# Step sizes of the state-space mixer as split products inside the projection, and expert tokens rounded in two halves

## The chip, the cores and the metric

The kernel runs on one core of a Trainium2 chip. The metric is the device time of one execution in microseconds. The time before is 2126.52 us, the median of three runs (2124.62 to 2127.43).

## The reference, cut to what matters

A backbone of two layers works on 256 context tokens and 256 latent tokens of width 1024, batch 1, in fp32. Layer 0 is grouped-query attention and a dense SwiGLU; layer 1 is a bidirectional Mamba-2 mixer and a mixture of eight SwiGLU experts of which each token takes two. The change touches the step sizes dt of the Mamba-2 mixer and the inputs of the experts.

```python
def project(a):                                   # a: normed, modulated tokens
    zxbcdt = a @ w_in                             # 1024 x (2048 + 3072 + 64)
    z, xbc, dt = jnp.split(zxbcdt, [SSD_D_INNER, SSD_D_INNER + SSD_CONV_CH], axis=-1)
    xbc = jax.nn.silu(_dwconv_centred(xbc, conv_w, conv_b))
...
    dt_f = jax.nn.softplus(dt[..., :SSD_N_HEADS] + dt_bias_f.astype(f32))
    dt_b = jax.nn.softplus(dt[..., SSD_N_HEADS:] + dt_bias_b.astype(f32))
...
# scan: dA = cumsum(dt * A), decays exp(dA), inputs x * dt
...
for e in range(N_EXPERTS):
    out = out + gates[..., e:e + 1] * _swiglu(x, w_gate[e], w_up[e], w_down[e])
```

## The kernel before, in words

Every engine has its own program, written out by hand in the order in which it is to run; semaphores tie them together. TensorE (PE) multiplies into eight PSUM banks, four for VectorE ("v") and four for ScalarE ("a"), taken in turn by counters v0 and a0 of each stage. VectorE is DVE, ScalarE is ACT, GpSimd is POOL; SyncE (SP) issues the loads of weights.

**Split products.** Large products are not done in fp32. Each operand is rounded by ScalarE to a one-pass format (the hi part, an fp32r tile), VectorE subtracts it from the original (the lo part), and TensorE adds three products, hi x hi, hi x lo, lo x hi. The helper `three` at the lines 2027 to 2029 issues them for the eight slices k of the contraction.

**The second layer's start.** After the dense channel mixer TensorE forms the modulation's columns and gates (`mod_columns`, `mod_gates`), then transposes the normed tokens (`norm_pe(2)`, line 2013). VectorE and ScalarE turn these by scale and shift into aT, eight slices of 128 x 512 (lines 1193 and 1195, 754 and 756). `at_ready(2)` holds TensorE until all are there. Then come 64 fp32 products with `w_dt` (line 2242), in four groups q, each of which signals `dt_used`; they read aT. ScalarE rounds aT in four pieces to a_hi (line 961), VectorE subtracts in four pieces into a_lo (line 1561). As a_lo lies where aT lies, each piece waits until TensorE has used aT (`dt_used`).

**The projection.** The 24 blocks ct (counted from 0) of 128 channels of x, B and C follow, 24 products of 512 columns each for the first 20 blocks, 256 for the last four. A block of the weights is in s_raw, rounded to s_hi by ScalarE (`round_scan`, line 949), with its remainder s_lo by VectorE (`rest_scan`, line 1540), two blocks to a tile. ScalarE copies a finished block to raw (line 996), VectorE convolves it (lines 1609 to 1612), ScalarE applies SiLU (line 979), TensorE transposes it three blocks later (`channels`, line 2251), and VectorE copies that out (line 1593).

**The step sizes.** Before the first convolution, VectorE adds the bias to dt (line 1563) and works out softplus (lines 1569 to 1584) with one Exp of ScalarE (line 971) between; the result is da. After it GpSimd prepares masks ld (line 676). TensorE first needs da behind the last block.

**The experts.** Each job j of a loop handles 128 tokens of an expert. TensorE gathers the tokens (`fetch`, two calls, at L1967), ScalarE scales and shifts them into xe (line 1075), rounds all of xe to xe_hi (`round_tokens`, line 1081), VectorE subtracts to xe_lo (`rest_tokens`, line 1835), and TensorE starts the gate product with `xlo_ready`. The order within a job is the list MSEQ of gate (G), up (U), transpose (T), down (D) items; the fetches X of the next job stand before its last three items. The weights' rounding is at line 1059 (m_hi), their remainder at line 1745 (m_lo).

## Time and profile before

| | |
|---|---|
| median of three runs | 2126.52 us |
| the profiled execution | 2126.86 us |
| its span, first to last instruction | 2124.9 us |
| TensorE (PE) busy | 2029.0 us, 95% |
| VectorE (DVE) busy | 1571.6 us, 74% |
| ScalarE (ACT) busy | 1103.1 us, 52% |
| GpSimd (POOL) busy | 110.3 us, 5% |
| mean granted clock of TensorE | 0.98 |

Busy time is that of one profiled execution. Matmuls are pipelined: one of 512 columns is listed with 0.39 us, and the next starts 0.23 us later. A number in brackets behind a row of the timeline is idle time of that engine just before, with what ended it.

### The profile page before, as it was taken

What the parts mean: (1) busy time and instruction counts of PE and PEld (TensorE: products, weight loads), DVE (VectorE), ACT (ScalarE), POOL (GpSimd) and SP (SyncE); (2) the same over time, 40 slices, a digit from 0 to 9 for tenths busy, and PEclk for the clock granted to TensorE, in tenths of its full rate; (3) what the DMA queues carried; (4) which work ended last, traced back from release to release, by engine and by line L of the source; (5) the groups of instructions that cost most, each with busy time, mean ns of one, the idle gap of its engine ahead of it and who ended that gap; (6) DMA issues with size and microseconds to landing.
All of it is one profiled execution on the core that took longest, in us unless ns stands there. A gap on an engine that the chain in (4) does not pass through costs nothing.

```text
span 2124.9 us, 27555 instructions
## 1 busy us (share of the span) xinstructions
PE 2029.0 (95%) x10098; PEld 1639.4 (77%) x10098; DVE 1571.6 (74%) x1519; ACT 1103.1 (52%) x1131; POOL 110.3 (5%) x77
## 2 busy tenths in 40 slices
PE   5999899999999999989888999999999999999997
PEld 4766678888888888857647888888888888888886
DVE  3675476666765686669637888888888879798898
ACT  3463422222222433422216777776877777687775
POOL 0001000000004100024200000000000000000100
PEclk9999999999999999999998999999999999999999
DMA  9362354344542123412046999999999999999994
GB/s 341 120 230 90 119 179 172 125 147 169 178 138 80 60 80 95 144 60 80 32 176 216 376 349 378 345 381 372 351 376 352 373 347 379 364 363 377 353 394 193
DMA packets 238187, 501.96 MB, mean 236 GB/s; under 512 B 10584, under 2 KB 51976, under 8 KB 238120
## 3 DMA queue, kind: packets, MB, share of 16 engines
q1 hardware_dynamic: 231976, 490.46, 64.3%
q0 software_dynamic: 1904, 5.89, 0.8%
q10 hardware_dynamic: 4240, 4.70, 0.6%
q8 instruction: 44, 0.72, 0.1%
q14 instruction: 23, 0.19, 0.0%
HBM read 494.71 MB, written 6.31 MB: 236 GB/s over the span
## 4 chain that ended last, share of the span: by engine, by line
PE 86%; DVE 8%; issue 2%; ACT 2%; DMA 1%; SPq 0%; ACTq 0%; DVEq 0%
PE PS L2448 13%; PE PS L2452 13%; PE PS L2451 13%; PE PS L2027 11%; PE PS L2029 11%; PE PS L2028 11%; PE PS L1967 3%; PE PS L2396 3%; DVE m_lo L1745 1%; PE PS L2491 1%; PE PS L2121 1%; DMA w_raw<-in_attn_w_qkv 1%; PE PS L2333 1%; PE PS L1980 1%; PE PS L2374 1%
## 5 line engine op out<-in xcount | busy, mean ns | idle before, releaser
L1745 DVE TENSOR_TENSOR m_lo<-m_raw,m_hi 128x2048 fp32r<-128x2048 f32 x336 | 751.3, 2287 | 139.9 <-ACT m_hi L1059 139.0
L1059 ACT ACTIVATE m_hi<-m_raw 128x2048 fp32r<-128x2048 f32 x336 | 621.6, 1908 | 67.1 <-DMA m_raw<-in_moe_w_gate 41.7
L2448 PE MATMUL PS<-m_hi,xe_hi 128*128 128x512 f32 x896 | 351.5, 392 | 9.8 <-DVE m_lo L1745 5.8
L2451 PE MATMUL PS<-m_lo,xe_hi 128*128 128x512 f32 x896 | 349.6, 390 | 0.0
L2452 PE MATMUL PS<-m_hi,xe_lo 128*128 128x512 f32 x896 | 349.6, 390 | 0.0
L2448 PEld LDWEIGHTS PS<-m_hi,xe_hi 128*128 128x128 f32 x896 | 168.7, 188 | 48.3 <-DVE m_lo L1745 9.0
L2452 PEld LDWEIGHTS PS<-m_hi,xe_lo 128*128 128x128 f32 x896 | 168.7, 188 | 35.4
L2451 PEld LDWEIGHTS PS<-m_lo,xe_hi 128*128 128x128 f32 x896 | 168.8, 188 | 34.5
L2448 PE MATMUL PS<-m_hi,hT_hi 128*128 128x512 f32 x448 | 179.3, 400 | 0.0
L2027 PE MATMUL PS<-a_hi,f_hi 128*128 128x512 f32 x448 | 175.3, 391 | 1.7 <-DVE a_lo L1408 1.7
L2452 PE MATMUL PS<-m_hi,hT_lo 128*128 128x512 f32 x448 | 174.9, 391 | 0.0
L2451 PE MATMUL PS<-m_lo,hT_hi 128*128 128x512 f32 x448 | 174.4, 389 | 0.0
L2029 PE MATMUL PS<-a_hi,f_lo 128*128 128x512 f32 x448 | 174.4, 389 | 0.0
L2028 PE MATMUL PS<-a_lo,f_hi 128*128 128x512 f32 x448 | 174.3, 389 | 0.0
L1403 DVE TENSOR_TENSOR f_lo<-f_raw,f_hi 128x2048 fp32r<-128x2048 f32 x42 | 100.3, 2394 | 71.7 <-ACT f_hi L891 71.7
L891 ACT ACTIVATE f_hi<-f_raw 128x2048 fp32r<-128x2048 f32 x42 | 80.0, 1910 | 108.9 <-DMA f_raw<-in_ffn_w_gate 69.7
L900 ACT ACTIVATE h_hi<-slab 128x512 fp32r<-128x512 f32 x28 | 17.7, 632 | 173.6 <-DVE slab L1423 173.6
L2027 PEld LDWEIGHTS PS<-a_hi,f_hi 128*128 128x128 f32 x448 | 84.1, 188 | 21.0 <-issue 2.4
L2452 PEld LDWEIGHTS PS<-m_hi,hT_lo 128*128 128x128 f32 x448 | 84.1, 188 | 18.4
L2029 PEld LDWEIGHTS PS<-a_hi,f_lo 128*128 128x128 f32 x448 | 84.1, 188 | 17.7
L2028 PEld LDWEIGHTS PS<-a_lo,f_hi 128*128 128x128 f32 x448 | 84.1, 188 | 17.2
L2451 PEld LDWEIGHTS PS<-m_lo,hT_hi 128*128 128x128 f32 x448 | 84.3, 188 | 16.2
(344 smaller groups left out, 3171.5 us busy)
## 6 DMA issues: line engine op xcount, KB each, us to landing
m_raw<-in_moe_w_gate SPq DMA_DIRECT2D x112, 1024.0 KB, 5.3
m_raw<-in_moe_w_up SPq DMA_DIRECT2D x112, 1024.0 KB, 5.5
m_raw<-in_moe_w_down SPq DMA_DIRECT2D x112, 1024.0 KB, 5.2
slab<-in_w_mod SPq DMA_DIRECT2D x19, 2048.0 KB, 9.8
s_raw<-in_ssd_w_in SPq DMA_DIRECT2D x20, 1024.0 KB, 5.3
f_raw<-in_ffn_w_gate SPq DMA_DIRECT2D x14, 1024.0 KB, 5.1
f_raw<-in_ffn_w_up SPq DMA_DIRECT2D x14, 1024.0 KB, 5.1
f_raw<-in_ffn_w_down SPq DMA_DIRECT2D x14, 1024.0 KB, 4.9
```

What stands on the lines that cost most here:

```text
L891: nc.scalar.activation(f_hi[:, slot, :], f_raw[:, slot, :], ACT.Copy).then_inc(fhi_ready, 1)
L1059: nc.scalar.activation(m_hi[:, v % HS_, :], m_raw[:, v % RS, :], ACT.Copy).then_inc(moe_hi, 1)
L1403: nc.vector.tensor_tensor(f_lo[:, slot, :], f_raw[:, slot, :], f_hi[:, slot, :].bitcast(F32), ALU.subtract)\
L1745: nc.vector.tensor_tensor(m_lo[:, v % RS, :], m_raw[:, v % RS, :], m_hi[:, v % HS_, :].bitcast(F32), ALU.subtract)\
L1967: last = nc.tensor.matmul(bank, a, b, start=(i == 0), stop=(i == len(pairs) - 1))
L2027: nc.tensor.matmul(bank, ah, bh, start=(start and i_ == 0), stop=False)
L2028: nc.tensor.matmul(bank, ah, bl, start=False, stop=False)
L2029: last = nc.tensor.matmul(bank, al, bh, start=False, stop=(stop and i_ == len(pairs) - 1))
L2396: last = nc.tensor.matmul(bank, gT[tt][:, 4 * u + k, :], w[:, k, hf * N:hf * N + N], start=(u == 0 and k == 0), stop=(u == nu - 1 and k == 3))
L2448: ins = nc.tensor.matmul(bank, hi, w_hi, start=start, stop=False)
L2451: nc.tensor.matmul(bank, hi, w_lo, start=False, stop=False)
L2452: return nc.tensor.matmul(bank, lo, w_hi, start=False, stop=stop)
```

## The change

**The step sizes.** The 64 fp32 products go, with `at_ready(2)` and `dt_used`. ScalarE rounds w_dt to w_dt_hi (in modb), VectorE subtracts to w_dt_lo (in place of w_dt). TensorE does 24 split products with w_dt as the stationary side, so that the result is 64 rows by 512 tokens, after block 1 of the projection. ScalarE copies it to dT, TensorE transposes it in four pieces after block 2. VectorE's arithmetic goes into three parts at the blocks 2, 3 and 4, and ScalarE's Exp to block 3.

**The experts' tokens.** The rounding to xe_hi and the subtraction to xe_lo are done for four slices at a time, each half behind its fetch, and the first half of the gate product waits for the first half alone.

```diff
--- before.py
+++ after.py
@@ -99,6 +99,7 @@
         alog_b = sb("alog_b", [P, 2 * SH])
         rout = sb("rout", [P, KD, NE])
         w_dt = sb("w_dt", [P, KD, 2 * SH])
+        w_dt_lo = nc.alloc_sbuf_tensor_at("w_dt_lo", [P, KD, 2 * SH], F32R, offset=nc.sbuf_base - 4 * KD * 2 * SH)
...
@@ -113,6 +114,9 @@
...+
+        w_dt_hi = nc.alloc_sbuf_tensor_at("w_dt_hi", [P, KD, 2 * SH], F32R, offset=modb_at + 4 * D)
+        dT = modb[0:2 * SH, 1, N:2 * N]
 
...
@@ -378,7 +382,7 @@
...
-                              ("dt", 1, 0), ("xbc", NXB, NCT), ("dec", 0, 1), ("z", 0, LT * INNER // N),
+                              ("dt", 2, 0), ("xbc", NXB, NCT), ("dec", 0, 1), ("z", 0, LT * INNER // N),
@@ -950,6 +954,9 @@
 
             def beside_root():
                 modb_copies()
+                act.wait_ge(modu_added, FC)
+                act.wait_ge(params_in, 16 * 9)
+                nc.scalar.activation(w_dt_hi[:, :, :], w_dt[:, :, :], ACT.Copy).then_inc(wdthi_ready, 1)
 
                 act.wait_ge(v_full, v0["mod1"])
                 round_scan(0)
@@ -965,10 +972,11 @@
             round_scan(2)
 
 
-            act.wait_ge(params_in, 16 * 9)
             nc.scalar.activation(alog_b[:, :], alog_b[:, :], ACT.Exp).then_inc(alog_ready, 1)
-            act.wait_ge(sp_in, 1)
-            nc.scalar.activation(sp_u, sp_a, ACT.Exp).then_inc(sp_exp, 1)
+
+            def step_sizes():
+                act.wait_ge(sp_in, 1)
+                nc.scalar.activation(sp_u, sp_a, ACT.Exp).then_inc(sp_exp, 1)
 
@@ -988,6 +996,14 @@
                 g = a0["xbc"] + ct
                 if ct >= 1:
                     silu_conv(ct - 1)
+                if ct == 2:
+
+                    act.wait_ge(v_full, v0["dt"] + 1)
+                    nc.scalar.activation(dT, v_bank(v0["dt"])[0:2 * SH, :], ACT.Copy).then_inc(v_free, 1)
+                    act.wait_ge(v_free, v0["dt"] + 1)
+                    act.sem_inc(dT_ready, 1)
+                if ct == 3:
+                    step_sizes()
                 act.wait_ge(a_full, g + 1)
                 if ct >= 2:
 
@@ -1076,9 +1092,9 @@
                                                scale=gcol[:, 1, k, 0:1], bias=modc[:, 24 + k, 0:1])
                 ins.then_inc(ma_free, 1)
 
-            def round_tokens(free):
+            def round_tokens(i, free):
                 act.wait_ge(ma_free, free)
-                nc.scalar.activation(xe_hi[:, :, :], xe, ACT.Copy).then_inc(xhi_ready, 1)
+                nc.scalar.activation(xe_hi[:, 4 * i:4 * i + 4, :], xe[:, 4 * i:4 * i + 4, :], ACT.Copy).then_inc(xhi_ready, 1)
 
 
             act.sem_inc(ma_free, 2)
@@ -1086,7 +1102,7 @@
             act.sem_inc(y_stored, 16)
             for i in range(2):
                 fetch(i, PS[:, 3 + i, :], i + 1)
-            round_tokens(4)
+                round_tokens(i, 3 + i)
             act.wait_ge(tables_ready, 1)
             last_job = act.value_load(tabi[0:1, EXTRA + 1:EXTRA + 2], min_val=NE - 1, max_val=NJ - 1)
 
@@ -1103,10 +1119,9 @@
                     if kind == "X" and more:
                         if cc == 0:
 
-                            act.wait_ge(xlo_ready, 1 + j)
+                            act.wait_ge(xlo_ready, 2 + 2 * j)
                         fetch(cc, ma_bank(it), m_a[it] + 3 + NMA * j)
-                        if cc == 1:
-                            round_tokens(m_a[it] + 1 + 2 + 2 + NMA * j)
+                        round_tokens(cc, m_a[it] + 1 + 2 + 2 + NMA * j)
                     elif kind == "G":
                         if cc >= 2:
 
@@ -1552,38 +1567,47 @@
 
 
 
-            g = v0["dt"]
             rest_scan(0)
             for q in range(4):
                 dve.wait_ge(ahi_ready, 4 + q + 1)
-
-                dve.wait_ge(*((dt_used, q + 1) if q < 3 else (v_full, g + 1)))
                 nc.vector.tensor_tensor(a_lo[:, 2 * q:2 * q + 2, :], aT[:, 2 * q:2 * q + 2, :],
                                         a_hi[:, 2 * q:2 * q + 2, :].bitcast(F32), ALU.subtract).then_inc(alo_ready, 1)
-            nc.vector.tensor_tensor(dt_[:, :, :], v_bank(g)[:, 0:T * 2 * SH].rearrange("p (t h) -> p t h", t=T),
-                                    dtb_b[:, :].unsqueeze(1).to_broadcast([P, T, 2 * SH]), ALU.add).then_inc(v_free, 1)
+            dve.wait_ge(wdthi_ready, 1)
+            nc.vector.tensor_tensor(w_dt_lo[:, :, :], w_dt[:, :, :], w_dt_hi[:, :, :].bitcast(F32), ALU.subtract).then_inc(wdtlo_ready, 1)
             rest_scan(1)
             rest_scan(2)
-            dve.wait_ge(v_free, g + 1)
             dtf = dt_[:, :, :].rearrange("p t h -> p (t h)")
-            nc.vector.scalar_tensor_tensor(out=sp_a, in0=dtf, scalar=-1.0, in1=dtf, op0=ALU.mult, op1=ALU.min).then_inc(sp_in, 1)
-            dve.wait_ge(sp_exp, 1)
...
+
+            def step_sizes(part):
+                if part == 0:
+                    g = v0["dt"] + 1
+                    dve.wait_ge(v_full, g + 1)
+                    nc.vector.tensor_tensor(dt_[:, :, :], v_bank(g)[:, 0:T * 2 * SH].rearrange("p (t h) -> p t h", t=T),
+                                            dtb_b[:, :].unsqueeze(1).to_broadcast([P, T, 2 * SH]), ALU.add).then_inc(v_free, 1)
+                    dve.wait_ge(v_free, g + 1)
+                    nc.vector.scalar_tensor_tensor(out=sp_a, in0=dtf, scalar=-1.0, in1=dtf, op0=ALU.mult, op1=ALU.min).then_inc(sp_in, 1)
+                elif part == 1:
+                    dve.wait_ge(sp_exp, 1)
+                    step(nc.vector.tensor_scalar(sp_a, sp_u, 2.0, None, ALU.add))
+                    step(nc.vector.reciprocal(sp_a, sp_a))
+                    step(nc.vector.tensor_tensor(sp_u, sp_u, sp_a, ALU.mult))
+                    step(nc.vector.tensor_tensor(sp_a, sp_u, sp_u, ALU.mult))
+                    step(nc.vector.tensor_scalar(sp_s, sp_a, 1.0 / 17.0, None, ALU.mult))
+                    for k in range(7, 3, -1):
+                        step(nc.vector.scalar_tensor_tensor(out=sp_s, in0=sp_s, scalar=1.0 / (2 * k + 1), in1=sp_a,
+                                                            op0=ALU.add, op1=ALU.mult))
+                else:
+                    for k in range(3, 0, -1):
+                        step(nc.vector.scalar_tensor_tensor(out=sp_s, in0=sp_s, scalar=1.0 / (2 * k + 1), in1=sp_a,
+                                                            op0=ALU.add, op1=ALU.mult))
+                    step(nc.vector.scalar_tensor_tensor(out=sp_s, in0=sp_s, scalar=1.0, in1=sp_u, op0=ALU.add, op1=ALU.mult))
+                    step(nc.vector.tensor_scalar(sp_a, dtf, 0.0, None, ALU.max))
+                    step(nc.vector.scalar_tensor_tensor(out=dtf, in0=sp_s, scalar=2.0, in1=sp_a, op0=ALU.mult, op1=ALU.add))
+
+                    dve.wait_ge(alog_ready, 1)
+                    nc.vector.scalar_tensor_tensor(out=da[:, :, :], in0=dt_[:, :, :], scalar=-1.0,
+                                                   in1=alog_b[:, :].unsqueeze(1).to_broadcast([P, T, 2 * SH]),
+                                                   op0=ALU.mult, op1=ALU.mult).then_inc(da_ready, 1)
 
@@ -1611,6 +1635,8 @@
                                                     op0=ALU.mult, op1=ALU.add))
                 nc.vector.scalar_tensor_tensor(out=dst, in0=src[:, :, 2:CTX + 2], scalar=w_col(2), in1=dst,
                                                op0=ALU.mult, op1=ALU.add).then_inc(conv_ready, 1)
+                if 2 <= ct <= 4:
+                    step_sizes(ct - 2)
                 if 2 <= ct <= NXB + 1:
                     channels_out(ct - 2)
                 if ct % 2 == 0 and ct >= 2:
@@ -1830,9 +1856,10 @@
             dve.sem_inc(tables_ready, 1)
 
 
-            def rest_tokens(j):
-                dve.wait_ge(xhi_ready, j + 1)
-                nc.vector.tensor_tensor(xe_lo[:, :, :], xe, xe_hi[:, :, :].bitcast(F32), ALU.subtract).then_inc(xlo_ready, 1)
+            def rest_tokens(i, j):
+                dve.wait_ge(xhi_ready, 2 * j + i + 1)
+                nc.vector.tensor_tensor(xe_lo[:, 4 * i:4 * i + 4, :], xe[:, 4 * i:4 * i + 4, :],
+                                        xe_hi[:, 4 * i:4 * i + 4, :].bitcast(F32), ALU.subtract).then_inc(xlo_ready, 1)
 
@@ -1853,7 +1880,8 @@
 
 
             dve.sem_inc(mv_free, 3)
-            rest_tokens(0)
+            for i in range(2):
+                rest_tokens(i, 0)
 
             def find_rows():
 
@@ -1923,8 +1951,8 @@
                         gather_gated(cc // 2)
                     elif kind == "D" and cc in (2, 4) and not more:
                         add_gathered(cc // 2 - 1)
-                    elif kind == "X" and cc == 1 and more:
-                        rest_tokens(j + 1)
+                    elif kind == "X" and more:
+                        rest_tokens(cc, j + 1)
                 if not more:
                     rest_outputs(2 * j)
 
@@ -2231,17 +2259,19 @@
                 mod_columns(b, v0["mod1"] + b)
             mod_gates()
             norm_pe(2)
-            at_ready(2)
-
-            pe.wait_ge(params_in, 16 * 9)
-            g = v0["dt"]
-            bank = open_v(g)
-            for q in range(4):
-                for t in range(T):
-                    for k in (2 * q, 2 * q + 1):
-                        last = nc.tensor.matmul(bank[:, t * 2 * SH:(t + 1) * 2 * SH], aT[:, k, t * P:t * P + P], w_dt[:, k, :],
-                                                start=(k, t) == (0, 0), stop=k == KD - 1, skip_group_check=True)
-                last.then_inc(dt_used if q < 3 else v_full, 1)
+            def step_sizes(part):
+                g = v0["dt"] + part
+                bank = open_v(g)
+                if part == 0:
+                    pe.wait_ge(wdtlo_ready, 1)
+                    last = three(bank[0:2 * SH, :], [((w_dt_hi[:, k, :], w_dt_lo[:, k, :]), (a_hi[:, k, :], a_lo[:, k, :]))
+                                                     for k in range(KD)])
+                else:
+                    pe.wait_ge(dT_ready, 1)
+                    for t in range(T):
+                        last = nc.tensor.transpose(bank[:, 2 * SH * t:2 * SH * t + 2 * SH], dT[:, t * P:t * P + P],
+                                                   ident[0:2 * SH, 0:2 * SH])
+                last.then_inc(v_full, 1)
 
             def channels(ct):
                 g = v0["xbc"] + ct
@@ -2266,6 +2296,8 @@
                       lo_from=4 if ct == 0 else None)\
                     .then_inc(a_full, 1)
 
+                if 1 <= ct <= 2:
+                    step_sizes(ct - 1)
                 if 3 <= ct <= NXB + 2:
                     channels(ct - 3)
 
@@ -2469,12 +2501,12 @@
 
                         pe.wait_ge(mv_free, m_v[it] - 1 + 3 + NMV * j)
                         bank = mv_bank(it)
-                    if it == ("G", 0):
-
-                        pe.wait_ge(xlo_ready, 1 + j)
                     if kind in "GU":
                         for half in range(2):
                             v = 2 * m_u[it] + half
+                            if it == ("G", 0):
+
+                                pe.wait_ge(xlo_ready, 1 + half + 2 * j)
                             pe.wait_ge(moe_lo, v + 1 + NHU * j)
                             hi = m_hi[:, v % HS_, :].rearrange("p (k n) -> p k n", k=4)
                             lo = m_lo[:, v % RS, :].rearrange("p (k n) -> p k n", k=4)
```

## Rows read from the trace of the kernel before

**Rows 1.** Page of the profile: busy time of TensorE, and its granted clock in 40 slices.

```profile
PE 2029.0 (95%) x10098; PEld 1639.4 (77%) x10098; DVE 1571.6 (74%) x1519; ACT 1103.1 (52%) x1131; POOL 110.3 (5%) x77
...
PEclk9999999999999999999998999999999999999999
```

**Rows 2.** Waits of TensorE, 715 to 945 us: who waited for whom, total, times, longest.

```profile
PE PS L2242 <- DVE AT L1195: 1.2, 1, 1.2
```

**Rows 3.** Timeline, 718.8 to 744 us: start, duration, engine, line, operation, tiles, shape, count.

```profile
727.68 5.38 PE L2013 MATMUL PS<-const,slab 128*128 128x128 f32 x32 [2.75 <-DVE slab L1185]
...
729.55 0.56 ACT L754 ACTIVATE AT<-PS,modc,gcol 128x256 f32<-128x256 f32 x1 [1.17 <-PE PS L2013]
...
733.61 2.28 DVE L1540 TENSOR_TENSOR s_lo<-s_raw,s_hi 128x2048 fp32r<-128x2048 f32 x1
...
734.24 3.90 ACT L961 ACTIVATE a_hi<-AT 128x1024 fp32r<-128x1024 f32 x4
734.25 7.33 PE L2242 MATMUL PS<-w_dt,AT 128*128 128x64 f32 x64 [1.20 <-DVE AT L1195]
736.33 1.23 DVE L1561 TENSOR_TENSOR a_lo<-AT,a_hi 128x1024 fp32r<-128x1024 f32 x1 [0.44 <-ACT a_hi L961]
...
741.39 0.48 PE L2027 MATMUL PS<-a_hi,s_hi 128*128 128x512 f32 x1
...
741.69 1.23 DVE L1561 TENSOR_TENSOR a_lo<-AT,a_hi 128x1024 fp32r<-128x1024 f32 x1 [0.56 <-PE PS L2242]
...
742.83 0.42 DVE L1563 TENSOR_TENSOR dt<-PS,dtb_b 128x256 f32<-128x256 f32 x1
```

**Rows 4.** Timeline, 1112 to 1146 us: the experts' start.

```profile
1128.65 1.50 ACT L1075 ACTIVATE H<-PS,modc,gcol 128x128 f32<-128x128 f32 x4 [0.81 <-PE PS L1967]
...
1131.28 1.23 DVE L1835 TENSOR_TENSOR xe_lo<-H,xe_hi 128x1024 fp32r<-128x1024 f32 x1 [0.31 <-ACT xe_hi L1081]
1132.05 1.28 ACT L1059 ACT_TABLE_LOAD   x1 [0.80 <-issue]
...
1132.64 0.79 PE L2448 MATMUL PS<-m_hi,xe_hi 128*128 128x512 f32 x1 [4.02 <-DVE xe_lo L1835]
```

**Rows 5.** Stretches: length, busy of PE, PEld, DVE, ACT, POOL (instructions), PEclk, DMA, GB/s.

```profile
728.00:728.50 0.50, 0.50 (x5) 0.50 (x3) 0.43 (x3) 0.38 (x1) 0.00 (x0) 0.50 1.11 354
871.00:874.00 3.00, 3.00 (x30) 3.00 (x28) 2.56 (x4) 2.36 (x3) 0.00 (x0) 1.00 0.59 157
874.00:879.00 5.00, 5.00 (x16) 3.99 (x16) 2.64 (x5) 2.47 (x3) 0.00 (x0) 0.66 0.31 119
940.00:944.00 4.00, 0.00 (x0) 0.00 (x0) 3.98 (x2) 0.00 (x0) 0.00 (x0) 0.87 0.00 0
1132.60:1137.10 4.50, 4.46 (x11) 3.50 (x12) 2.11 (x3) 4.47 (x4) 0.00 (x0) 0.50 0.00 0
```

**Rows 6.** Chain of work, 760 to 780 us: start, duration, work.

```profile
769.33 0.43 PE PS L2251 x4
...
775.23 0.44 PE PS L2251 x4
```

**Rows 7.** Timeline of TensorE, 17 to 30 us: narrow products.

```profile
19.14 1.95 PE L1980 MATMUL PS<-slab,cstat 128*32 128x128 f32 x64
```

**Rows 8.** Timeline of VectorE, 741.5 to 770 us.

```profile
751.83 3.19 DVE L1577 SCALAR_TENSOR_TENSOR mod_all<-mod_all 128x256 f32<-128x256 f32 x7
...
757.22 2.27 DVE L1610 SCALAR_TENSOR_TENSOR slab<-slab,cols 128x512 f32<-128x512 f32 x1
```

**Rows 9.** The same stretches' view for 799 to 805 us.

```profile
799.00:805.00 6.00, 6.00 (x32) 5.00 (x30) 4.85 (x5) 1.11 (x2) 0.00 (x0) 1.00 0.57 178
```

**Rows 10.** Timeline of two engines, 1225 to 1262 us: a turn from expert to expert.

```profile
1249.98 8.90 DVE L1745 TENSOR_TENSOR m_lo<-m_raw,m_hi 128x2048 fp32r<-128x2048 f32 x4 [0.46 <-ACT m_hi L1059]
...
1256.00 0.39 PE L2452 MATMUL PS<-m_hi,hT_lo 128*128 128x512 f32 x1
...
1257.27 0.49 PE L2448 MATMUL PS<-m_hi,xe_hi 128*128 128x512 f32 x1 [0.88 <-DVE m_lo L1745]
```

More of the change, by code:

```diff
@@ L284, in backbone @@
         dve_step, act_step = sem("dve_step"), sem("act_step")
-        dt_used = sem("dt_used")
+        wdthi_ready, wdtlo_ready, dT_ready = (sem(n) for n in ("wdthi_ready", "wdtlo_ready", "dT_ready"))
         pads_ready, conv_ready, convs_ready, bT_ready = (sem(n) for n in (
@@ L1565, in _ @@
+            nc.vector.tensor_tensor(w_dt_lo[:, :, :], w_dt[:, :, :], w_dt_hi[:, :, :].bitcast(F32), ALU.subtract).then_inc(wdtlo_ready, 1)
             rest_scan(1)
             rest_scan(2)
-            dve.wait_ge(v_free, g + 1)
             dtf = dt_[:, :, :].rearrange("p t h -> p (t h)")
-            nc.vector.scalar_tensor_tensor(out=sp_a, in0=dtf, scalar=-1.0, in1=dtf, op0=ALU.mult, op1=ALU.min).then_inc(sp_in, 1)
-            dve.wait_ge(sp_exp, 1)
-            step(nc.vector.tensor_scalar(sp_a, sp_u, 2.0, None, ALU.add))
@@ L1572, in _ @@
-            step(nc.vector.reciprocal(sp_a, sp_a))
-            step(nc.vector.tensor_tensor(sp_u, sp_u, sp_a, ALU.mult))
-            step(nc.vector.tensor_tensor(sp_a, sp_u, sp_u, ALU.mult))
-            step(nc.vector.tensor_scalar(sp_s, sp_a, 1.0 / 17.0, None, ALU.mult))
-            for k in range(7, 0, -1):
-                step(nc.vector.scalar_tensor_tensor(out=sp_s, in0=sp_s, scalar=1.0 / (2 * k + 1), in1=sp_a,
-                                                    op0=ALU.add, op1=ALU.mult))
@@ L1579, in _ @@
-            step(nc.vector.scalar_tensor_tensor(out=sp_s, in0=sp_s, scalar=1.0, in1=sp_u, op0=ALU.add, op1=ALU.mult))
-            step(nc.vector.tensor_scalar(sp_a, dtf, 0.0, None, ALU.max))
-            step(nc.vector.scalar_tensor_tensor(out=dtf, in0=sp_s, scalar=2.0, in1=sp_a, op0=ALU.mult, op1=ALU.add))
-            dve.wait_ge(alog_ready, 1)
-            nc.vector.scalar_tensor_tensor(out=da[:, :, :], in0=dt_[:, :, :], scalar=-1.0,
-                                           in1=alog_b[:, :].unsqueeze(1).to_broadcast([P, T, 2 * SH]),
-                                           op0=ALU.mult, op1=ALU.mult).then_inc(da_ready, 1)
+            def step_sizes(part):
[27 more added lines that the diff above has]
+                                                   op0=ALU.mult, op1=ALU.mult).then_inc(da_ready, 1)
```

## The prediction, made before the change was run

> **What bounds the kernel now.** I read the page first. TensorE is busy for 2029.0 us, 95% of the span, and its granted clock is full in all but one of forty slices [rows 1]. So the reader is to see that a microsecond counts only where it moves TensorE. I then asked who TensorE waits for around the second layer's start: between 715 and 945 us there are five waits, and the one within the projection's stage is that of 1.2 us ahead of the step sizes' products, line 2242 [rows 2]. TensorE runs from 734 to past 930 us without a stop, so whatever is added to or taken from its queue there moves the end by as much. Next I read the order of time around the two places that the change touches: 727 to 743 us [rows 3], where layer norm 2 ends and the projection begins, and 1126 to 1137 us [rows 4], where the experts begin. Last, tables of stretches for the granted clock [rows 5].
>
> The profiled execution took 2126.86 us, of which 2124.9 are span; the median of three is 2126.52, 0.34 lower. The sum is made against the profiled execution and carried to the median.
>
> **Start of the projection: earlier by 4.2 us.** Before, transposes end at 727.68 + 5.38 = 733.06; the 64 fp32 products of line 2242 run from 734.25 for 7.33 us; the first projection product starts at 741.39 [rows 3]. VectorE's remainders a_lo are held back by them: 0.44 us idle ahead of the first and 0.56 ahead of the last (the other two have 0.56 as well) [rows 3]. After, VectorE does s_lo from 733.61 for 2.28 us, to 735.89. ScalarE's four a_hi start at 734.24 and take 3.90 in all, so the first is there by about 735.3: it holds nothing back. The first a_lo, 1.23 us, starts as the one before it ends; operations of VectorE overlap by 0.09 (741.69 + 1.23 against 742.83) [rows 3], so it ends at about 735.80 + 1.23 = 737.03. From there to TensorE's product I take 0.13, what the experts' start shows (1131.28 + 1.23 = 1132.51 to 1132.64) [rows 4]: 737.16. That is 741.39 − 737.16 = **−4.23 us**. The next a_lo follow at 1.14 us, while TensorE needs six products, about 1.36, for each: no stall.
>
> **The step sizes' new products: +5.5 us.** They are 24 products of 512 columns, as many as one block of the projection. A block with its four transposes takes 775.23 − 769.33 = 5.90 us, the transposes 0.43 of it [rows 6]: **+5.47 us**. That the stationary side has 64 columns and not 128 I cost at nothing; the nearest row of a narrow one, 64 products of 32 columns on 128 in 1.95 us [rows 7], is 0.030 each, and would bound the whole from below at 0.7 us, but those move 128 columns and stand four side by side, so I keep the upper value. The four transposes of a 64 x 128 piece: at most a block's 0.43, at least half; I take **+0.40**. TensorE's work falls by 7.33 − 5.87 = 1.46 us, and yet −4.23 + 5.47 + 0.40 = **+1.64 us**. The reader is to see why less work costs time: 7.33 us of old products lay in a hole in which TensorE must wait for a_lo anyway; the new ones stand where there is no hole.
>
> **TensorE's clock: +1.8 us.** With the old products gone TensorE is idle from 733.06 to 737.16, 4.1 us. Before the experts it is idle for 4.02 us [rows 4], and then its clock is at half: 11 products in 4.46 us after 1132.6 [rows 5], 0.41 each against a full 0.227 (5.44 over 24), a loss of 11 x 0.18 = 2.0 us. After the sums of line 1967 the stretch 874 to 879 us stands at 0.66, 16 products where 22 fit: 6 x 0.227 = 1.4 us lost [rows 5]. Before the transposes of norm 2, an idle time of 2.75 us is followed by 0.50 [rows 3, 5]. The 1.20 us ahead of line 2242 are not. So 4.1 us without a product should bring half clock for part of the first block: 1.4 to 2.0 us, taken as **+1.8**. The Trainium skill (TensorE: Matmul & The Clock Gate, "Why this matters for your kernels") asks for no idle gaps of TensorE between bursts of matmuls, as they take it back to 4/8; this is the rule that speaks against this change, and by it the loss is there, without it the sum ends at +1.1.
>
> **What lies beside.** The rounding w_dt_hi (128x512) on ScalarE comes ahead of s_hi of the scan; ScalarE has 1.17 us idle before line 754 at 729.55 [rows 3], and a rounding of twice that size takes about 1 us (3.90 over four), so about 0.5: hidden. Without that cover it would cost 0.5. Its partner w_dt_lo on VectorE is at most half an a_lo, 0.6, and stands behind the four a_lo; behind it wait the remainders of weights for blocks 2 and 3 and more, 12 us ahead of their use: hidden. VectorE's arithmetic of the step sizes (seven steps of line 1577 take 3.19 us [rows 8], some 9 us with the reciprocal and the others) is spread over blocks 2 to 4. ScalarE gains two waits, dT's and sp_in's. Queued behind them are its copies of the projection's banks, of which four are in use; each wait is for work of the same block, so they cost a bank's return a few us against 17 us of cover. Two more table loads of ScalarE (1.28 each [rows 4]) lie there too. None is on the path.
>
> **The experts' tokens in halves: −0.5 us.** ScalarE idles 0.81 us between the two fetches; the first half's rounding goes there. VectorE idles 0.31 ahead of xe_lo [rows 4], so it is free at 1130.97; half of 1.23 is about 0.65, and with 0.13 TensorE could start at 1131.75, 0.89 earlier. But each engine also loads a register after the tables; ScalarE's first instruction behind that stands at 1132.05 after 0.80 us of issue [rows 4]. Taking this for TensorE leaves 0.59; bounds 0 and 0.89. It stands at half clock, where a gain may shrink by up to half: **−0.5**. At the seven turns from one expert to the next there is 0.88 us idle at 1257.27 [rows 10], put down to m_lo; all seven sum to 5.8. But VectorE's four m_lo began at 1249.98 and the one needed, the second of 2.2 each, is ready by 1254.5, while the last product of the turn starts at 1256.00 [rows 10]. So this is the turn of the loop itself, and the halves give nothing there; the tokens are ready six us before. What is late next after the start is TensorE itself.
>
> **Sum.** −4.23 + 5.47 + 0.40 + 1.8 − 0.5 = **+2.9 us**: 2129.8 profiled, 2129.5 for the median.
>
> **Rivals.**
> 1. The clock holds over the 4.1 us (or its later falls, near 874 and 1131 us, come out shorter by as much). Speaks for it: after 940 us TensorE is idle for 4 us and the stretch still averages 0.87 [rows 5]. Against: the rows above. Time: 2.9 − 1.8 = +1.1, 2127.6.
> 2. Slower: the 64-column products count for too little work, and the clock falls a second time behind them. For: after 871 us TensorE was busy without a gap with 32-column products, and then fell (874 to 879 at 0.66) [rows 5]. Against: those move 32 columns, the new ones 512, and line 2242's own 64-column movers kept 1.00. It decides if a stretch at 0.5 starts at about 755 us. Price another 1.8: +4.7, 2131.2, over the 0.2% line.
> 3. VectorE falls behind. It is busy 4.85 of 6 us where nothing is added [rows 9], so the 9 us of steps become a backlog, and a step of the convolution beside GpSimd's ld takes 2.27 us [rows 8] where it has 0.75 elsewhere in this profile, 3 us more for two. The backlog peaks near 7 us; it decides at 14 us, where the transposes of three blocks earlier come late. Price beyond that: its excess, 2 to 4 us, so 2131 to 2133.
> 4. The halves don't do what they say (TensorE held by the register load): +3.4, 2129.9, within the forecast.
> 5. Faster: the narrow products cost as little as their lower bound, 0.7 us: 2.9 − 4.8 = −1.9, and with the clock held −3.7; beyond −4.25 only with a shorter clock fall later too.
>
> **How the numbers follow.** Forecast with rival 4: 0.62. Rival 1: 0.15. Rival 2: 0.13. Rival 3: 0.04. Rival 5: 0.06. About 0.2%, 4.25 us, is what a measurement here can tell from no change. Faster by more: 0.04, part of rival 5. Slower by more: rivals 2 and 3 with the forecast's upper tail (two clock losses of 2.0, no gain at the experts: +4.4), 0.22. Same: 0.74. The range takes in rival 1 with a full 0.9 at the experts (+0.6) and rival 2: 2126.9 to 2131.5.
>
> **What would show it.** The first projection product near 737.2; a stretch at 0.50 within 737 to 743; 24 products and 5.5 us between blocks 1 and 2; no idle TensorE to 931; experts starting 0.6 us earlier relative to xe_hi's fetch; turns still 0.83 each. It would be wrong if the first block starts late (a_lo waits for something that I missed), if the clock doesn't fall, or if narrow products run faster.

## The result, and the profile after

The changed kernel takes 2129.93 us (median of 18 runs, 2128.06 to 2131.76), the kernel before 2126.19 (18 runs): a ratio of 1.0017 [1.0011, 1.0023], 3.74 us slower. The ratio lies within 0.2%, the upper end of its interval (in brackets, 95%) does not. The forecast was +2.9 us. The profiled execution took 2130.72 us.

The page of the changed kernel, its head and three of its rows by slices, against [rows 1]:

```profile
span 2128.6 us, 27510 instructions
PE 2029.6 (95%) x10062; PEld 1637.6 (77%) x10062; DVE 1572.9 (74%) x1528; ACT 1107.7 (52%) x1143; POOL 111.3 (5%) x77
...
PE   5999899999999899989888999999999999999997
...
PEclk9999999999999999999998999999999999999999
```

At the size of the page nothing is to be seen: TensorE is busy 0.6 us longer, while the span grew by 3.7. TensorE's waits between 715 and 945 us, line waited for and who ended it, total, times, longest:

```profile
PE PS L2055 <- DVE a_lo L1573: 4.1, 1, 4.1
PE PS L2041 <- DVE slab L1200: 2.8, 1, 2.8
PE PS L2365 <- DVE slab L1661: 1.4, 1, 1.4
PE PS L2017 <- DVE slab L1476: 0.6, 1, 0.6
```

Against [rows 2], the 1.2 us ahead of the fp32 products is gone, and one of 4.1 ahead of the first block is new. Nothing waits inside the projection. The timeline of the changed kernel at the places of [rows 3], [rows 8] and [rows 4] (start, duration, engine, line, work, idle time before it):

```profile
726.40 0.65 ACT L959 ACTIVATE w_dt_hi<-w_dt 128x512 fp32r<-128x512 f32 x1
727.63 5.38 PE L2041 MATMUL PS<-const,slab 128*128 128x128 f32 x32 [2.76 <-DVE slab L1200]
729.49 0.56 ACT L758 ACTIVATE AT<-PS,modc,gcol 128x256 f32<-128x256 f32 x1 [0.64 <-PE PS L2041]
733.56 2.28 DVE L1555 TENSOR_TENSOR s_lo<-s_raw,s_hi 128x2048 fp32r<-128x2048 f32 x1
734.20 3.90 ACT L968 ACTIVATE a_hi<-AT 128x1024 fp32r<-128x1024 f32 x4
735.76 4.62 DVE L1573 TENSOR_TENSOR a_lo<-AT,a_hi 128x1024 fp32r<-128x1024 f32 x4
737.12 0.47 PE L2055 MATMUL PS<-a_hi,s_hi 128*128 128x512 f32 x1 [4.11 <-DVE a_lo L1573]
...
738.13 0.60 PE L2056 MATMUL PS<-a_lo,s_hi 128*128 128x512 f32 x1
738.53 0.63 PE L2057 MATMUL PS<-a_hi,s_lo 128*128 128x512 f32 x1
...
749.73 0.40 PE L2055 MATMUL PS<-a_hi,w_dt_hi 128*64 128x512 f32 x1
749.97 0.39 PE L2056 MATMUL PS<-a_lo,w_dt_hi 128*64 128x512 f32 x1
...
755.02 0.39 PE L2057 MATMUL PS<-a_hi,w_dt_lo 128*64 128x512 f32 x1
755.25 0.39 PE L2055 MATMUL PS<-a_hi,s_hi 128*128 128x512 f32 x1
...
760.78 0.46 PE L2272 MATMUL PS<-const,modb 64*128 64x64 f32 x4
761.18 0.50 PE L2055 MATMUL PS<-a_hi,s_hi 128*128 128x512 f32 x1
...
1134.20 0.17 DVE L1855 CAST tabi<-tabf 128x5 int32<-128x5 f32 x1
1134.62 1.29 DVE L1861 TENSOR_TENSOR xe_lo<-H,xe_hi 128x512 fp32r<-128x512 f32 x2 [0.25 <-DVE tabi L1855]
1135.46 1.28 ACT L1075 ACT_TABLE_LOAD   x1 [1.25 <-issue]
1135.82 0.79 PE L2480 MATMUL PS<-m_hi,xe_hi 128*128 128x512 f32 x1 [3.81 <-DVE xe_lo L1861]
```

The first product of the projection starts at 737.12, 4.27 us earlier than before. From the fifth product on (738.13) they come 0.40 to 0.43 us apart instead of 0.23. The stretches of 1 us show why; the last three figures are TensorE's granted clock, DMA share and GB/s:

```profile
737.00:738.00 1.00, 0.88 (x4) 0.78 (x5) 1.00 (x1) 1.00 (x2) 0.00 (x0) 1.00 0.00 0
738.00:739.00 1.00, 1.00 (x5) 0.77 (x4) 1.00 (x2) 1.00 (x2) 0.00 (x0) 0.57 0.06 16
739.00:740.00 1.00, 1.00 (x4) 0.81 (x3) 1.00 (x2) 1.00 (x2) 0.00 (x0) 0.50 0.00 0
...
741.00:742.00 1.00, 1.00 (x4) 0.73 (x3) 1.00 (x1) 1.00 (x2) 0.00 (x0) 0.72 0.00 0
742.00:743.00 1.00, 1.00 (x6) 0.82 (x5) 1.00 (x1) 1.00 (x1) 0.00 (x0) 1.00 0.00 0
...
752.00:753.00 1.00, 1.00 (x6) 0.58 (x5) 0.69 (x1) 0.28 (x1) 0.00 (x0) 1.00 1.05 369
...
878.00:881.50 3.50, 3.50 (x10) 2.71 (x9) 1.90 (x4) 1.50 (x2) 0.00 (x0) 0.51 0.28 107
```

The clock is at its lower level, 1.2 GHz, from 738.1 to 741.6 us, so half of those 3.4 us, 1.7, is lost. It stays at 2.4 GHz through the 24 products on w_dt (749.73 to 755.25, 5.52 us), and falls once more behind the sums (878 to 881.5), as before.

**Where the time went.** Three marks cut the span; each length is the difference of two start times in one profile. "To z" runs from the start of norm 2's transposes (727.68 before, 727.63 after) to the first product behind the sums (873.93, 877.42); "to experts" from there to the first expert product; "rest" from that to the end of the span.

| | to z | to experts | rest |
|---|---|---|---|
| before | 146.25 | 258.71 | 992.3 |
| after | 149.79 | 258.40 | 992.8 |
| difference | +3.54 | −0.31 | +0.5 |

The sum, +3.7, matches the measured +3.74 of the medians. To z it is made of −4.2 (earlier start), +5.5 (products), +1.7 (clock) and a rest of +0.5 that holds the four transposes. In the rest, between 2010 and 2030 us, stand two waits of which the kernel before has none; together they are more than the +0.5:

```profile
PE PS L2480 <- DVE m_lo L1771: 0.5, 1, 0.5
PE PS L2480 <- DVE modb L1944: 0.4, 1, 0.4
```

They stand in the profile of the repeated run below as well (0.5 and 0.3), and in those of all kernels below with split step sizes but the one with the filled hole. Of those with the fp32 products only the one with the tokens' part alone has a wait there, of 0.2. No run tells what brings them.

### The profile page after: what moved, and what is told of

It reads as the page before. It is cut to its first block, busy times and chain, and to the rows that moved or that the text cites. A ratio compares the mean times of both kernels' runs of the same rounds, so it can differ in the third digit from the quotient of the medians.

```text
span 2128.6 us, 27510 instructions
## 1 busy us (share of the span) xinstructions
PE 2029.6 (95%) x10062; PEld 1637.6 (77%) x10062; DVE 1572.9 (74%) x1528; ACT 1107.7 (52%) x1143; POOL 111.3 (5%) x77
## 4 chain that ended last, share of the span: by engine, by line
PE 82%; DVE 9%; issue 3%; ACT 3%; DMA 2%; SPq 0%; ACTq 0%; DVEq 0%; PEldq 0%
PE PS L2480 13%; PE PS L2484 13%; PE PS L2483 13%; PE PS L2055 11%; PE PS L2057 11%; PE PS L2056 10%; PE PS L2428 3%; PE PS L1995 2%; DVE m_lo L1771 1%; PE PS L2149 1%; PE PS L2523 1%; ACT H L1091 1%; DMA w_raw<-in_attn_w_qkv 1%; PE PS L2365 1%; PE PS L2008 1%
```

## Experiments

All ratios are to the kernel before, on the same chip; their intervals reach about 1.9 us to either side. Each kernel has one profile, so what is read from a timeline or a stretch below is one execution. Executions of one kernel differ: the kernel before had a mean granted clock of 0.978 to 0.981 in them, where one stretch of 3.4 us at half clock makes 0.0008.

**One half of the change at a time.** The steps' part alone (tokens whole, as before):

```diff
-            def round_tokens(i, free):
+            def round_tokens(free):
                 act.wait_ge(ma_free, free)
-                nc.scalar.activation(xe_hi[:, 4 * i:4 * i + 4, :], xe[:, 4 * i:4 * i + 4, :], ACT.Copy)...
+                nc.scalar.activation(xe_hi[:, :, :], xe, ACT.Copy).then_inc(xhi_ready, 1)
...
-                                pe.wait_ge(xlo_ready, 1 + half + 2 * j)
+                        pe.wait_ge(xlo_ready, 1 + j)
```

> The changed kernel with the step-size part alone; the experts' tokens are rounded and subtracted whole, as before. T (the new products stand where there is no hole, the hole costs clock): first block of the projection at 737.1, clock at half for 3.4 us from about 738, first product behind the sums 3.5 us later than before, experts' start 3.5 later, so +3.5 to +4.0 us against the kernel before. Rival R (the loss comes from the experts' halves or their added waits): this kernel within 1 us of before. Rival N (narrow products cheap): less than +1.

Measured: 2130.51 against 2126.26, 1.0019 [1.0010, 1.0028], +4.25. To z it needs 150.43 us, 0.64 more than the changed kernel, and the reason is the clock, in the stretches of this run:

```profile
736.00:738.00 2.00, 0.17 (x1) 0.20 (x2) 2.00 (x3) 2.00 (x3) 0.00 (x0) 0.50 0.00 0
738.00:742.00 4.00, 4.00 (x10) 3.13 (x11) 4.00 (x5) 4.00 (x3) 0.00 (x0) 0.50 0.02 4
```

So the loss comes from the steps' part; the rival that put it on the halves falls. The profile is that of the slowest of the eleven executions (2132.01). The same idle hole (4.08 us) here brings a lower stretch twice as long, from 735.9 to 742.7; its first 1.9 us lie in the idle time itself, and of the other 4.9 us half, 2.4, is lost. So the clock's term is 1.7 or 2.4 for one and the same code of this stage.

The tokens' part alone, on the kernel before (the same lines the other way round):

> The kernel before with the experts' tokens in halves alone. T: TensorE starts the first expert 0.2 to 0.3 us earlier behind the tables (its first product 1.62 us behind the table's last cast, not 1.85), the seven turns stay at 0.85 us each, in all -0.2 to -0.5 us, not to be told from no change. Rival R (the halves cost at each turn): +1 or more, turns longer than 0.85.

Measured: 2126.43 against 2126.26, 1.0002 [0.9993, 1.0011], +0.2. The halves by themselves can't be told from nothing in the time. In the order of time the first expert product stands 1.53 us behind the last cast (1131.14 to 1132.67), where 1.62 was expected and the kernel before has 1.85.

**The changed kernel again**, with the later kernels, for the size of the whole:

> The changed kernel as it is, beside the kernel of e9_later_sums on one chip. Theory A: +3.7 us against before, fall behind the sums present. Rival B says the same of this one; it serves as the line from which e9 is read.

Measured: 2129.89 against 2126.05, 1.0019 [1.0010, 1.0028], +3.84.

**The hole filled.** 34 transposes of the identity, useless work, stand in the hole of the changed kernel, ahead of the wait for a_lo.

```diff
             norm_pe(2)
+            bank = open_v(v0["dt"])
+            for n in range(34):
+                nc.tensor.transpose(bank[:, 0:P], ident, ident)
```

> The changed kernel with 34 transposes of the identity into an unused bank, in the hole between the norm's transposes and the projection (about 3.7 us of TensorE work that nothing needs). T: the granted clock stays full, the first block takes 5.5 us and not 7.1, and with as much more work the kernel is 1.7 us faster than the changed one, so +2.0 us against before. Rival C (the clock is no cost, or falls anyway): the time is the changed kernel's or later, +3.7 or more against before.

Measured: 2126.47 against 2126.26, 1.0002 [0.9993, 1.0011], +0.2, so 3.5 us less than the changed kernel for adding work; the expected +2.0 lies within the interval too. Timeline, then stretches of this run:

```profile
728.58 5.38 PE L2041 MATMUL PS<-const,slab 128*128 128x128 f32 x32 [2.75 <-DVE slab L1200]
733.79 3.88 PE L2264 MATMUL PS<-const 128*128 128x128 f32 x34
738.07 0.47 PE L2055 MATMUL PS<-a_hi,s_hi 128*128 128x512 f32 x1 [0.40 <-DVE a_lo L1573]
738.38 0.39 PE L2056 MATMUL PS<-a_lo,s_hi 128*128 128x512 f32 x1
```

```profile
738.00:740.00 2.00, 1.93 (x9) 1.65 (x10) 2.00 (x2) 2.00 (x3) 0.00 (x0) 1.00 0.00 0
...
878.00:881.50 3.50, 3.50 (x17) 2.92 (x16) 1.20 (x3) 2.20 (x2) 0.00 (x0) 1.00 0.07 23
```

The projection starts as far behind the norm's transposes as in the changed kernel (9.49 us in both), so the transposes cost nothing, and behind them the clock does not fall. To z it takes 148.14, 1.65 less than the changed kernel: that is the clock's term, shown. But the second row shows more: the fall behind the sums is missing too, for another 1.6 us (from z to the 16 products of line 2349 it takes 43.62 us against 45.23; line 2317 in the kernel before), and the end is 0.6 us shorter, without the two late waits. So in the profile the change answers for one of two falls; how many of the other executions lack the second isn't known.

**The size of the new products.** Three of the 24 are left, so seven of eight slices are left out of the step sizes.

```diff
                     last = three(bank[0:2 * SH, :], [((w_dt_hi[:, k, :], w_dt_lo[:, k, :]), (a_hi[:, k, :], a_lo[:, k, :]))
-                                                     for k in range(KD)])
+                                                     for k in range(1)])
```

> The changed kernel with 3 products for the step sizes in place of 24: seven of the eight slices of the contraction are left out, so the step sizes are those of one slice. T (each narrow product costs as much as a wide one and nothing hides it): 21 x 0.23 = 4.8 us off the changed kernel, all of it at the end of the projection, so -1.1 us against the kernel before. Rival N (narrow products cost what the 32-column ones cost, 0.03 us, or hide behind other waits): less than 1 us off the changed kernel, +3 against before.

Measured: 2123.36 against 2126.70, 0.9984 [0.9974, 0.9993], −3.3. To z: 144.96, so 21 products are worth 149.79 − 144.96 = 4.83 us, 0.230 each, and all 24 are worth 5.52. In its profile another 1.6 us of the gain is again the fall behind the sums, which it doesn't have.

**Part of the products in the hole.** Eight products (w_dt_hi and w_dt_lo on the first four slices of a_hi) need no a_lo; they go ahead of the projection, and the subtraction to w_dt_lo goes up before the norm.

```diff
+            for k in range(4):
+                if k % 2 == 0:
+                    pe.wait_ge(ahi_ready, 4 + k // 2 + 1)
+                nc.tensor.matmul(bank[0:2 * SH, :], w_dt_hi[:, k, :], a_hi[:, k, :], start=k == 0, stop=False)
+                nc.tensor.matmul(bank[0:2 * SH, :], w_dt_lo[:, k, :], a_hi[:, k, :], start=False, stop=False)
...
+                    for k in range(4):
+                        nc.tensor.matmul(bank[0:2 * SH, :], w_dt_hi[:, k, :], a_lo[:, k, :], start=False, stop=False)
```

> The changed kernel with the same 24 products, of which 8 (w hi and w lo by the rounded tokens, slices 0 to 3) stand in the hole ahead of the projection, as they don't need the tokens' remainders; the subtraction for w lo goes ahead of the norm's copies on VectorE. T (the place, not the amount of work, made the loss): 8 x 0.23 = 1.8 us less, idle time of TensorE 2.2 us and not 4.1, so the clock falls later or not at all, up to 1.7 less; the projection starts at 737.2 as in the changed kernel; +0.2 to +1.9 us against before. Rival P (the amount counts, or the earlier subtraction delays the norm's copies): +3.5 or more.

Measured: 2127.03 against 2126.70, 1.0002 [0.9993, 1.0011], +0.3: most of the loss is taken back. Its timeline:

```profile
727.92 5.38 PE L2041 MATMUL PS<-const,slab 128*128 128x128 f32 x32 [2.76 <-DVE slab L1200]
735.69 0.41 PE L2267 MATMUL PS<-a_hi,w_dt_hi 128*64 128x512 f32 x1 [2.39 <-ACT a_hi L968]
...
737.56 0.39 PE L2055 MATMUL PS<-a_hi,s_hi 128*128 128x512 f32 x1
```

The hole is 2.39 us, and behind it the clock holds. Eight products have gone where they cost little (1.85 us of work, 0.15 us of later start), and the clock's 1.7 is saved: to z it takes 146.40, 3.39 less than the changed kernel. The fall behind the sums is missing here as well, but in the whole it gains nothing: from line 2349's products to the experts this run needs 214.00 us against 213.17, and from there to the end 993.3 against 992.8.

**The other way to use the hole.** The kernel before, whose fp32 products wait for all slices; here each group waits for its own two.

```diff
             norm_pe(2)
-            at_ready(2)
-
             pe.wait_ge(params_in, 16 * 9)
...
             for q in range(4):
+                pe.wait_ge(v_free, v0["norm2"] + q + 1)
+                pe.wait_ge(a_free, a0["norm2"] + q + 1)
```

> The kernel before, with one edit: the fp32 products of the step sizes no longer wait for all of aT but for their two slices (group q). T (what fills the hole is free, what lies behind it costs): they start at about 733.1, end at 740.4, the projection starts at 740.4 and not 741.4, clock full: -1.0 us against before. Rival D (a_lo or VectorE would hold the projection anyway): it still starts at 741.4, no change.

Measured: 2123.01 against 2126.26, 0.9986 [0.9977, 0.9995], −3.25. Its timeline:

```profile
727.96 5.38 PE L2013 MATMUL PS<-const,slab 128*128 128x128 f32 x32 [2.76 <-DVE slab L1185]
733.18 7.26 PE L2242 MATMUL PS<-w_dt,AT 128*128 128x64 f32 x64
740.24 0.47 PE L2027 MATMUL PS<-a_hi,s_hi 128*128 128x512 f32 x1
```

No hole is left at all. The projection starts 12.28 us behind the norm's transposes instead of 13.71, so 1.4 us are gained there, where 1.0 was expected. In this profile 1.6 more come because the sums' fall stays out once more.

**Both together**, the early fp32 products and the tokens' halves:

> The fp32 products started early as in e4_early_fp32, with the experts' tokens in halves. T: e4's gain (-1.3 us by its own trace at the projection's start; its runs gave -3.3) and 0.3 us at the experts' start: -1.6 us, down to -3.6 if e4's median holds. Rival Q (e4's median was the luck of the clock): -1.0 to -1.6. The two differ by about as much as the interval.

Measured: 2123.00 against 2126.70, 0.9982 [0.9973, 0.9991], −3.7, more than rival Q's −1.0 to −1.6. Like the one with the early products alone it beats both kernels, and the two can't be told apart; its profile lacks the sums' fall too.

**The fall behind the sums.** It went missing in kernels that touch nothing of it, even in the one with the tokens' part alone, whose work up to there is that of the kernel before. Its stretch, for the row of 874 to 879 us in [rows 5]:

```profile
875.00:880.00 5.00, 5.00 (x24) 4.17 (x24) 2.64 (x5) 2.36 (x3) 0.00 (x0) 1.00 0.33 125
```

So one and the same program falls in one profile and not in another, and a missing fall can't be put down to an edit from one profile. Nor does this kernel's median, +0.2, show the 1.6 us as a gain. Two kernels were run on it. First, on the kernel before, the 28 sums dealt out behind the last three blocks:

```diff
             for ct in range(NCT):
...
                     channels(ct - 3)
+                if ct >= NCT - 3:
+                    some_sums(ct - NCT + 3)
```

> The kernel before, with the 28 small products of line 1967 (the sums behind the projection, 3.0 us of 32-column products in one piece) dealt out behind its last three blocks. T (a piece of TensorE's time with so few columns lets the clock fall in some executions, which costs 1.7 us and makes runs of the same kernel differ): no clock fall within 5 us of the projection's end; -0.8 to -1.7 us in the median. Rival F (the fall has another cause): a stretch at half clock stays near 875 us, no change.

Measured: 2126.70 against 2126.70, 1.0001 [0.9992, 1.0010]: no gain, though its clock is full throughout there. The fall is absent, as theory T had it, and the time unchanged, as rival F had it. As the fall is missing above with the sums in one piece too, its absence here says nothing of dealing them out. To the sums' end it takes what the kernel before takes, the 1.6 us behind them is gained, and it is given back later: from line 2317's products to the experts it needs 214.77 us against 213.47. Second, the changed kernel with eight useless wide products ahead of the sums:

```diff
+            for n in range(8):
+                nc.tensor.matmul(bank, a_hi[:, 0, 0:P], a_hi[:, 0, :], start=True, stop=True)
```

> The changed kernel with 8 wide products whose result nobody reads, 1.8 us of TensorE work, ahead of the small sums behind the projection (line 1967 of the kernel before). Theory A (whether the clock falls behind the sums hangs on when they start, counted from the clock's last rise, and the changed kernel stands at a bad point as the one before does; kernels that started them 1.4 us earlier or 1.9 later had no fall): no stretch at half clock behind the sums, 43.6 us and not 45.2 from the first product behind them to line 2349's, so the 1.8 us of added work cost the whole 0.2 us: +3.9 us against the kernel before, unless a later stretch gives part of it back (up to 1.3). Rival B (the fall comes with the sums wherever they stand, and its absence elsewhere was chance): +5.5 us against before, 45.2 us for that stretch.

Measured: 2130.10 against 2126.05, 1.0020 [1.0011, 1.0029], +4.05, next to the +3.84 of the changed kernel in the same series. The interval is too wide to part the two expectations. The stretches of the run show no fall, as theory A has it:

```profile
875.00:878.00 3.00, 3.00 (x28) 2.92 (x26) 2.65 (x3) 0.97 (x3) 0.00 (x0) 1.00 0.90 320
878.00:881.50 3.50, 3.50 (x19) 2.99 (x19) 1.14 (x4) 2.36 (x3) 0.00 (x0) 1.00 0.05 15
```

1.8 us of work was added, the fall is missing, and the time is nearly the same. The four profiles of the changed kernel, its repetition, the steps' part alone and the one that waits for both halves all have the fall. That speaks for the sums' place in time having a say in whether the clock falls behind them, but doesn't show it: it is one profile, and the added products also change what stands ahead of the sums.

**The experts' start.** In the changed kernel TensorE waits for both halves again, while ScalarE and VectorE keep theirs.

```diff
-                                pe.wait_ge(xlo_ready, 1 + half + 2 * j)
+                                pe.wait_ge(xlo_ready, 2 + 2 * j)
```

> The changed kernel, but TensorE starts the first expert only with both halves of the tokens' remainders; ScalarE and VectorE still work in halves. T (the load of a register behind the tables sets TensorE's start at the first expert, 1.6 us behind the last cast, and the halves of VectorE end shortly after it): TensorE starts 0.2 us later than in the changed kernel, 1.8 us behind the cast, which is about where the kernel before stood. Rival X (the first half's remainder sets the start): 0.6 us later, 2.2 us behind the cast.

Measured: 2129.95 in its one execution. What counts is the order of time behind the table's last cast:

```profile
1133.29 0.17 DVE L1855 CAST tabi<-tabf 128x5 int32<-128x5 f32 x1
1133.71 1.29 DVE L1861 TENSOR_TENSOR xe_lo<-H,xe_hi 128x512 fp32r<-128x512 f32 x2 [0.25 <-DVE tabi L1855]
...
1135.13 0.79 PE L2480 MATMUL PS<-m_hi,xe_hi 128*128 128x512 f32 x1 [4.09 <-DVE xe_lo L1861]
```

From the cast to the product it takes 1.84 us here, 1.62 in the changed kernel, and 1.85 before (the cast at 1130.79, the product at 1132.64 of [rows 4]). With both halves awaited TensorE starts 0.13 us behind xe_lo's end (1135.00), as before. With one half awaited the data is there by 1134.62 + 0.65 = 1135.27, and TensorE starts at 1135.82, half a microsecond later. So something else holds it from then on, which no run names, and behind the cast the halves save 0.22 us, not 0.5. Over a longer length nothing of it is to be seen: from line 2349's products to the first expert product it takes 213.17 us here and in the changed kernel, and 213.19 with the tokens whole (the steps' part alone), whose way from z to the experts, 258.42, has the −0.31 of the table too. So that difference isn't shown to be the halves'.

## Why the prediction was right, and where it wasn't

**Start of the projection, −4.23.** Measured 737.12 for 737.16, −4.22 counted from the norm's transposes. Each link stood as worked out: s_lo ends, a_lo is 1.23 long, TensorE follows in 0.13.

**24 narrow products, +5.47.** 5.52 by their timeline and by the kernel with three of them. Half the width of the stationary side saves nothing, so rival 5 falls; its nearest row, the 32-column products, was a bad one, as expected there.

**Four transposes, +0.40.** 760.47 to 761.18 holds one product (0.23) and the transposes, so 0.48. Half the rows save nothing here either.

**The clock, +1.8.** 1.7 by the rows at 0.50, and 1.65 by the filled hole. Rival 1 falls. By the Trainium skill (TensorE: Matmul & The Clock Gate, "Why this matters for your kernels"), whose rule is to leave no idle gaps between bursts of matmuls, the loss had to come, and the trace agrees. The upper bound of 2.0 was too low: 2.4 in the profile of the kernel with the steps' part alone. The rows before showed a stretch whose start I couldn't see inside an idle time, and I took the lost time of one place as the bound of another.

**A second fall behind the narrow products (rival 2).** The clock is at 1.00 from 742 to 878 us, so the rival is out. The row after 871 us that spoke for it was about something else, the 32-column sums, behind which the clock falls in some profiles and holds in others.

**VectorE's backlog (rival 3).** No wait of TensorE in the projection. ScalarE's rounding of w_dt was hidden in the idle time ahead of line 758, which shrank from 1.17 to 0.64 us.

**The halves, −0.5: this term failed.** It was mis-sized: 0.22 in the trace. I took the release of TensorE from ScalarE's row, whose first instruction comes 1132.05 [rows 4] − 1130.79 = 1.26 us behind the cast, and so allowed 0.59. TensorE itself took 1.62 from the same cast, which is 0.36 more. That a register load holds it, as rival 4 has it, no run shows. The turns between experts stayed as they were (0.86 at 1260.54 for the 0.88 of [rows 10]), as forecast.

**The sum.** With the measured terms, −4.22 + 5.52 + 0.48 + 1.7 − 0.22 = +3.3, and the +0.5 at the end that no step had foreseen makes it +3.8 against a measured +3.74. The distance between +2.9 and +3.7 is thus the halves' missing 0.3 and that end. Part of the agreement is luck: the sum counts the fall behind the sums as the same before and after, which it was in both profiles, but it goes missing in others, for 1.6 us. "Within 0.2%" holds for the ratio, 1.0017, and for all but the end of its interval.

**What stays open.** What decides whether the clock falls behind the sums. The sums' start in the span doesn't: at 873.45 and 873.67 us (the repeated run and the one that waits for both halves) it fell, at 873.68 (the filled hole) it didn't. The start counted from the clock's last rise differs there, as that rise lay within the first block in the first two (740.7 and 740.5) and at 732.5 in the third. But in the kernel before the sums start at 870.89, 139.5 us behind the last rise (731.3), and in the one with the tokens' part alone at 872.00, 139.4 behind its own (732.6): the clock falls in the one and not in the other. If this distance decides, a tenth of a microsecond is enough. Open are also the late waits, and the length from line 2317's products to the experts, 212.6 to 213.5 us in most kernels and 214 to 214.8 in three. In those three TensorE is busy from 1034 to 1041 us at 0.50, while in the changed kernel the clock is full from 1032 to 1045; its low stretch comes before.

## What to carry to other kernels

Ask of work on a bound engine not how long it is but what it stands in. Here 7.3 us of slow products in a hole were cheaper than 5.5 us of fast ones behind it, and starting the slow ones 1.35 us earlier (5.22 us behind the start of norm 2's transposes instead of 6.57) beat both; where work must leave a hole, leave a part of it there. When the effect looked for is 1 to 4 us, look at the granted clock of every later stage, in more than one profile, before giving a cause: in the profiles of three kernels here some half of the gain came from a fall that went missing 130 us further on, and that fall goes missing without any edit ahead of it.

## What the runs showed of the hardware that I had not expected

- A hole of 2.39 us was followed by full clock, one of 4.1 by 1.2 GHz, in one profile for 3.4 us and in another, from within the hole on, for 6.8. The 2.75 us ahead of norm 2's transposes were followed by 1.2 GHz, before and after.
- Transposes of the identity kept the clock at 2.4 GHz through the hole (34 in 3.88 us).
- A run of 28 products of 32 columns, 3.0 us long, was followed by 3.4 us at 1.2 GHz in five profiles and by full clock in seven, also where the program up to there is the same: 1.6 us.
- A product of 512 columns costs 0.230 us with 64 stationary columns and 0.227 with 128.
- From VectorE's last cast of the tables to TensorE's first expert product it took 1.53 to 1.63 us in the eight profiles in which TensorE waits for one half, with 1.62 in the changed kernel; to ScalarE's first instruction behind it 1.26, before and after.
